# Laying the second merging step of a blocked triangular inverse on two column halves of TensorE

### Which function is being tuned?

```python
def gated_delta_rule(q, k, v, g, beta):
    ...
    decay = jnp.exp(jnp.where(causal, G[..., :, None] - G[..., None, :], -jnp.inf))
    kk = jnp.einsum('bnhcd,bnhmd->bnhcm', kc, kc)
    L = jnp.where(strict, bc[..., None] * kk * decay, 0.0)
    rhs = jnp.concatenate([vc * bc[..., None], kc * (bc * jnp.exp(G))[..., None]], axis=-1)
    sol = lax.linalg.triangular_solve(L, rhs, left_side=True, lower=True, unit_diagonal=True)
    ...

def hybrid_mixer(h, ...):
    z = h @ w_in
    ...
    merged = g_att * (y_att @ w_branch_attn) + g_dn * (y_dn @ w_branch_delta)
    return merged @ w_out

# per layer: x = x + hybrid_mixer(rms_norm(x)); x = x + relu(rms_norm(x) @ w_up)**2 @ w_down
```

### Which lines change?

Blocks 2p and 2p+1 are handled as a pair: their products alternate between output rows 0 to 63 and 64 to 127 of one PSUM bank (two column halves of TensorE), for z and for u. The copies of the even block stay on ScalarE, those of the odd block go to VectorE. `z64` and `u64` are called twice instead of four times and stand in another order with the query slots, the slots of the ring wait for the second signal instead of the fourth, and the two `z32` calls stand on either side of a slot of `gd` instead of ahead of it.

```diff
@@ -292,9 +292,9 @@
                     elif grown == [1]:
                         sp.wait_ge(kv_mm, N_KV)
                     elif grown == [2]:
-                        sp.wait_ge(z6_mm, NB)
+                        sp.wait_ge(z6_mm, 2)
                     elif grown == [3]:
-                        sp.wait_ge(u6_mm, NB)
+                        sp.wait_ge(u6_mm, 2)
                     elif grown == [4]:
                         sp.wait_ge(vtr_mm, NH)
                         sp.wait_ge(own_mm, done("dq"))
@@ -648,6 +648,7 @@
 
             tiles = [(slice(64 * a, 64 * a + 32), slice(64 * a + 32, 64 * a + 64)) for a in range(2)]
             z_of = z_tmp.rearrange("p (q i n) -> p q i n", q=2, i=16)
+            z6 = z_tmp.rearrange("p (q h n) -> p q h n", q=2, h=NH)
 
             def z32(tp):
                 for i in range(16):
@@ -672,27 +673,26 @@
                                   start=i == 0, stop=True, skip_group_check=True)
                 m.then_inc(wb_mm, 1)
 
-            def z64(t):
-                pe.wait_ge(u_ok, 2 + 2 * (t // 2))
-                pe.wait_ge(wb_ok, 1 + t // 2)
-                if t == 0:
-                    pe.wait_ge(pl_ok, 2)
+            def z64(p):
+
+                pe.wait_ge(u_ok, 2 + 2 * p)
+                pe.wait_ge(wb_ok, 1 + p)
+                pe.wait_ge(pl_ok, 2)
                 for h in range(NH):
-                    m = pe.matmul(ps[0:64, (0, 1, 4, 5)[t], C * h:C * h + C], lmat[C:P, t, h, 0:C], tt[C:P, t, h, C:P],
-                                  start=h == 0, stop=True, skip_group_check=True)
+                    for i in range(2):
+                        m = pe.matmul(ps[64 * i:64 * i + 64, 4 * p, C * h:C * h + C], lmat[C:P, 2 * p + i, h, 0:C],
+                                      tt[C:P, 2 * p + i, h, C:P], start=h == 0, stop=True, skip_group_check=True)
                 m.then_inc(z6_mm, 1)
 
-            def u64(t):
-                pe.wait_ge(z6_ok, t + 1)
-                if t == 0:
-                    pe.wait_ge(vt_ok, NH)
-                    pe.wait_ge(pl_ok, 6)
-                if t == 1:
-                    pe.wait_ge(acc_a, ACCS.index("gd") + 1)
-                zv = z_tmp.rearrange("p (q h n) -> p q h n", q=2, h=NH)[0:C, t % 2, :, :]
+            def u64(p):
+
+                pe.wait_ge(z6_ok, 2 * p + 2)
+                pe.wait_ge(vt_ok, NH)
+                pe.wait_ge(pl_ok, 6)
                 for h in range(NH):
-                    m = pe.matmul(ps[0:64, (2, 3, 0, 1)[t], C * h:C * h + C], dinv[0:C, t, h, :], zv[:, h, :],
-                                  start=h == 0, stop=True, skip_group_check=True)
+                    for i in range(2):
+                        m = pe.matmul(ps[64 * i:64 * i + 64, 2 - p, C * h:C * h + C], dinv[0:C, 2 * p + i, h, :],
+                                      z6[0:C, i, h, :], start=h == 0, stop=True, skip_group_check=True)
                 m.then_inc(u6_mm, 1)
 
             def key_rows(t):
@@ -703,8 +703,8 @@
 
             pe.wait_ge(xd_ok, 2)
             z32(0)
+            own_slot("gd", 2)
             z32(1)
-            own_slot("gd", 2)
             pe.wait_ge(conv_ok, N_KV)
             uw32(0)
             value_rows(7)
@@ -713,15 +713,12 @@
             uw32(1)
             query_slot(0)
             z64(0)
+            query_slot(1)
+            u64(0)
             z64(1)
-            query_slot(1)
-            z64(2)
-            z64(3)
-            u64(0)
+            query_slot(2)
+            pe.wait_ge(u_ok, 4)
             u64(1)
-            query_slot(2)
-            u64(2)
-            u64(3)
             pe.wait_ge(z6_ok, NB)
             key_rows(0)
             query_slot(3)
@@ -1119,33 +1116,28 @@
 
             z6 = z_tmp.rearrange("p (q h n) -> p q h n", q=2, h=NH)
 
-            def z6_copy(t):
-                act.wait_ge(z6_mm, t + 1)
-                if t >= 2:
-                    act.wait_ge(u6_mm, t - 1)
-                act.activation(z6[0:C, t % 2], ps[0:64, (0, 1, 4, 5)[t], :].rearrange("p (h n) -> p h n", h=NH),
-                               ACT.Copy).then_inc(z6_ok, 1)
-
-            def u6_copy(t):
-                act.wait_ge(u6_mm, t + 1)
-                act.activation(tt[0:C, t, :, C:P], ps[0:64, (2, 3, 0, 1)[t], :].rearrange("p (h n) -> p h n", h=NH), ACT.Copy,
+            def z6_copy(p):
+                act.wait_ge(z6_mm, p + 1)
+                if p:
+                    act.wait_ge(u6_mm, 1)
+                act.activation(z6[0:C, 0], ps[0:64, 4 * p, :].rearrange("p (h n) -> p h n", h=NH), ACT.Copy).then_inc(z6_ok, 1)
+
+            def u6_copy(p):
+                act.wait_ge(u6_mm, p + 1)
+                act.activation(tt[0:C, 2 * p, :, C:P], ps[0:64, 2 - p, :].rearrange("p (h n) -> p h n", h=NH), ACT.Copy,
                                scale=-1.0).then_inc(u6_ok, 1)
 
             z_copies(0)
+            silu(15)
             z_copies(1)
-            silu(15)
             uw_copies(0)
             value_out(7)
+            uw_copies(1)
             copy_acc("gd", gd)
-            uw_copies(1)
             z6_copy(0)
+            u6_copy(0)
             z6_copy(1)
-            u6_copy(0)
-            z6_copy(2)
             u6_copy(1)
-            z6_copy(3)
-            u6_copy(2)
-            u6_copy(3)
             act.wait_ge(own_mm, done("dq"))
             for half in range(2):
                 act.activation(zq[:, S * half:S * half + S], ps[:, 6 + half, :], ACT.Copy).then_inc(acc_a, 1)
@@ -1396,6 +1388,25 @@
                 dve.wait_ge(ktr_mm, t + 1)
                 dve.tensor_tensor(tail_of[t], heads((4, 0, 4)[t]), cols(tcol[:, 8 * t:8 * t + 8], NH), ALU.mult).then_inc(tk_ok, 1)
 
+            z6 = z_tmp.rearrange("p (q h n) -> p q h n", q=2, h=NH)
+
+            def z6_odd(p):
+
+                dve.wait_ge(z6_mm, p + 1)
+                if p:
+                    dve.wait_ge(u6_mm, 1)
+                dve.tensor_copy(z6[0:C, 1], ps[64:P, 4 * p, :].rearrange("p (h n) -> p h n", h=NH)).then_inc(z6_ok, 1)
+
+            def u6_odd(p):
+
+                dve.wait_ge(u6_mm, p + 1)
+                dve.tensor_scalar(tt[0:C, 2 * p + 1, :, C:P], ps[64:P, 2 - p, :].rearrange("p (h n) -> p h n", h=NH), -1.0, None,
+                                  ALU.mult).then_inc(u6_ok, 1)
+
+            z6_odd(0)
+            u6_odd(0)
+            z6_odd(1)
+            u6_odd(1)
             for t in range(NB - 1):
                 tail_keys(t)
 
```

### What did one profiled run look like?

One profiled execution on the slowest core, in us unless ns is written; L12 is line 12 of the kernel. 1 busy time (PEld: TensorE's weight loads), 2 busy tenths in 40 slices (PEclk: granted clock), 3 DMA queues, 4 the chain that ended last, 5 costly groups with the idle time before them and its releaser, 6 DMA issues.

```text
span 316.6 us, 4717 instructions; the slowest of 8 cores (311.7 to 316.6 us)
## 1 busy us (share of the span) xinstructions
PE 292.5 (92%) x1930; PEld 179.6 (57%) x1930; DVE 154.7 (49%) x312; ACT 119.7 (38%) x214; POOL 47.4 (15%) x31
## 2 busy tenths in 40 slices
PE   0699999999999999999997999998979999999992
PEld 0247786776677666666653577777835433333320
DVE  0841744885767989999960003869442200000001
ACT  1934376259676627433466122345210000000001
POOL 2006433231403032000097100001000000000000
PEclk9999999999999999999999999999999999999999
DMA  7994699972490422579989999869699999999970
GB/s 167 307 291 139 252 347 301 282 271 120 167 352 13 199 99 100 201 240 277 354 278 283 344 342 332 311 201 313 248 308 321 346 354 344 341 351 343 352 299 33
DMA packets 14789, 83.27 MB, mean 263 GB/s; under 512 B 2576, under 2 KB 2864, under 8 KB 6448
## 3 DMA queue, kind: packets, MB, share of 16 engines
q1 hardware_dynamic: 12816, 80.03, 74.4%
q10 hardware_dynamic: 1952, 2.94, 3.3%
HBM read 82.69 MB, written 0.28 MB: 262 GB/s over the span
## 4 chain that ended last, share of the span: by engine, by line
PE 45%; DVE 24%; DMA 18%; ACT 8%; issue 3%; SPq 0%; DVEq 0%; ACTq 0%
DMA arena<-w_own 10%; PE ps L452 9%; PE ps L409 8%; DVE arena L1248 6%; PE ps L464 5%; PE ps L819 4%; DVE arena L1368 4%; DVE arena L1288 3%; DMA arena<-scr_g 3%; DVE arena L1371 3%; DMA arena<-w_kv 3%; PE ps L869 2%; DMA scr_g<-arena 2%; PE ps L749 2%; PE ps L739 2%
## 5 line engine op out<-in xcount | busy, mean ns | idle before, releaser
L452 PE MATMUL ps<-arena 128*64 128x512 f32 x328 | 77.1, 599 | 3.3 <-issue 2.1
L409 PE MATMUL ps<-h_hi,w_hi 128*128 128x512 f32 x128 | 53.4, 417 | 2.0 <-DVE w_lo L1220 2.0
L409 PE MATMUL ps<-h_hi,w_lo 128*128 128x512 f32 x128 | 50.7, 396 | 0.0
L409 PE MATMUL ps<-h_lo,w_hi 128*128 128x512 f32 x128 | 50.7, 396 | 0.0
L452 PEld LDWEIGHTS ps<-arena 128*64 128x64 f32 x328 | 22.1, 136 | 43.2 <-issue 39.7
L1248 DVE SCALAR_TENSOR_TENSOR arena<-ps,arena 128x511 f32<-128x511 f32 (+2 forms) x48 | 35.9, 748 | 12.1 <-ACT arena L919 10.8
L365 POOL TENSOR_TENSOR w_lo<-arena,w_hi 128x1024 fp32r<-128x1024 f32 x11 | 26.5, 2405 | 89.8 <-ACT w_hi L907 89.8
L409 PEld LDWEIGHTS ps<-h_hi,w_hi 128*128 128x128 f32 x128 | 24.5, 192 | 17.2 <-issue 7.2
L409 PEld LDWEIGHTS ps<-h_hi,w_lo 128*128 128x128 f32 x128 | 24.5, 191 | 5.5
L409 PEld LDWEIGHTS ps<-h_lo,w_hi 128*128 128x128 f32 x128 | 24.6, 192 | 4.8 <-issue 0.2
L919 ACT ACTIVATE arena<-ps,arena 128x512 f32<-128x512 f32 x16 | 11.0, 685 | 36.0 <-DVE ps L1237 36.0
(11 more groups left out here) (221 smaller groups left out, 399.7 us busy)
## 6 DMA issues: line engine op xcount, KB each, us to landing
arena<-w_own SPq DMA_DIRECT2D x56, 1024.0 KB, 11.2
late<-w_own SPq DMA_DIRECT2D x9, 1024.0 KB, 13.7
arena<-w_kv SPq DMA_DIRECT2D x16, 512.0 KB, 4.8
arena<-x_t SPq DMA_DIRECT2D x4, 512.0 KB, 9.8
arena<-scr_g ACTq DMA_DIRECT2D x4, 512.0 KB, 11.6
late<-row_params SPq DMA_DIRECT2D x1, 768.0 KB, 7.4
arena<-consts ACTq DMA_DIRECT2D x1, 426.0 KB, 6.6
late<-scr_g ACTq DMA_DIRECT2D x1, 256.0 KB, 10.1
```

Source lines behind the costliest of these rows:

```text
L409: m = pe.matmul(out_ap, lhs[a], rhs[b], start=first and n == 0, stop=last and n == 2)
L452: m = pe.matmul(ps[64 * half:64 * half + 64, ACC_BANK[name], :], lhs(k), w[:, kk, 512 * half:512 * half + 512], start=k == 0, stop=k == to ...
```

### How fast was the old version?

| what | value |
|---|---|
| runs | 318.33 and 342.11 us (median 330.22) |
| profiled execution | 318.4 us, span of the slowest core 316.6 us |
| spans of the cores | 311.7 to 316.6 us |
| granted TensorE clock | 0.993 to 0.999 |
| TensorE busy | 292.5 us, 92% of the span |
| VectorE, ScalarE, GpSimd busy | 154.7, 119.7, 47.4 us |
| moved by DMA | 83.27 MB, mean 263 GB/s |

### Did it help?

New time over old: 0.9929, so faster.

The changed kernel takes 0.9929 of the time of before, with a 95% interval of 0.9896 to 0.9962: about 2.3 us less of some 319 us. Run again on another chip it took 0.9903 (0.9866 to 0.994), about 3.1 us less. In most executions of both kernels the cores of a die ran at a lower clock, which makes the medians over all of them 341.09 us (changed) and 342.04 us (before), while the ratios and the executions called undisturbed here leave those out. The undisturbed executions of the first comparison took 315.63 to 317.9 us, those of before 318.33 to 320.43 us.

What follows compares the result with a forecast made beforehand. The prediction took TensorE to bound the kernel where the change acts: small products from 8 to about 4.3 us save 3.7 us, counted as 3.3 us for possible losses, so 318.4 us becomes 315.1 us, range 311.8 to 318.6 us.

Steps and rivals of the forecast that it cites:

- the small products: Products of the second merging step, between query slots: halving on two column halves, about 8 us to 4.3 us, 3.7 us saved.
- The copies were forecast to stay hidden: Eight copies of z and u, four each on ScalarE and VectorE: hidden behind query slots before and after the change.
- The end was forecast to follow: End of the kernel: TensorE's lead counts only if transfers start earlier, which they can as its recursion frees buffers sooner.
- the idle gaps of DMA: 205 to 210 and 225 to 230 us: DMA 4.6 us idle, both gaps ending when TensorE's recursion frees buffers.
- the last transfer of weights sets the time: At the end: issued at 275.63, 33.17 us to land, with the queue full there.
- the base of the sum: Whole kernel before the change: its profiled execution of 318.4 us, from which 3.3 us were taken.
- the term for what lies ahead of the products: Ahead of the small products: TensorE's unexplained wait of 2.07 us, left in the time.
- the stop of 2.07 us: Ahead of the small products: TensorE waited 2.07 us for nothing that the profile shows.
- The forecast's way to a slower time: Faster bursts of short instructions bring one or two more unexplained stops, lead lost to the queue: about 320.5 us.
- weight loads that don't overlap: In the small products: might lose some of the 3.7 us; with the full queue, reason to count 3.3 us.
- the full queue: Transfers at the end: might lose some of the 3.7 us; with weight loads, reason to count 3.3 us.

### Why was the prediction right in its mechanism and where it missed?

**The main cause is that the 64x64 products of two blocks run beside each other on two column halves of TensorE.** The forecast was that the small products halve as the streamed projections do, from about 8 us to 4.3 us. A burst for two blocks went from 2.0 us to 1.08 us, and the stage, from the first of these products to the first transposed key, from 15.3 us to 11.8 us on average. On cores where no stop fell into it the stage went from 15.0 to 11.3 us, the 3.7 us of the forecast. With the products put on one half again and all else of the change kept, the bursts took 2.00 to 2.04 us and the kernel 1.0037 (0.9974 to 1.01) of the time of before: nothing is left of the gain. The Trainium skill's page TensorEngine Tiling (Array Packing), section Theoretical Speedup, allows up to twofold where a dimension is 64 or less; by that rule the trace's 1.9-fold is nearly all there is.

**The copies were forecast to stay hidden, and the runs agree.** With all eight on ScalarE the stage kept 11.3 to 12.4 us on seven of eight cores and the ratio was 0.994 (0.9887 to 0.9993), not distinguishable from the change's 0.9929 and 0.9903. In the section PSUM Bottleneck that page of the Trainium skill advises both ScalarE and VectorE for the copies; here the run shows no gain from it: a copy takes 0.59 us, and the block of query projections that TensorE works on meanwhile takes 3.64 us.

**The end was forecast to follow, since the idle gaps of DMA would close.** It followed: from the first transposed key on, the time to the second branch is 43.4 us before and after, and from there to the last matmul 78.5 and 78.6 us on average. DMA was busy 0.83 of 200 to 230 us on average before and 0.92 after, so that gaps closed in part. That the last transfer of weights sets the time is too strong, though: it lay on the chain of waits on six of eight cores before, but after the change on one of six undisturbed cores and, in the second profile, on five of eight. On the others the last 96 records of the projections ran some 21 us without a wait, so TensorE and the transfers finish nearly together. The run with the transfers held until after the 32x32 products shows the other side: some 5 us of DMA time thrown away came back as 4.8 us more at the end.

**The step that failed is the base of the sum, 318.4 us, the profiled execution of before.** The forecast took 3.3 us off it and gave 315.1 us, with a range of 311.8 to 318.6 us. One of the two times of before then known was 342.11 us. Over all executions the median of before came out at 342.04 us, so the base was 23.6 us too low for it, and the changed kernel's at 341.09 us, outside the range. What sets those executions apart, in both kernels, is a granted clock of 0.81 to 0.95 on some of their cores. The undisturbed executions, 315.63 to 317.9 us, lie in the range but all above 315.1 us: even among its own kind the base was the low end, as those of before took 318.33 to 320.43 us.

**The saving was a little too large, by the term for what lies ahead of the products.** I forecast 3.3 us less; measured was 0.9929 (0.9896 to 0.9962) of the time of before, 2.3 us less, and on a second chip 0.9903 (0.9866 to 0.994), 3.1 us. The forecast's 0.9896 (315.1 of 318.4) lies at the edge of the first interval and inside the second. The term took the stop of 2.07 us ahead of the products as a constant and left it in. It isn't one: it was 0 to 2.07 us on the eight cores of the profile of before, 0.27 to 2.88 us on six cores after, and 1.14 to 3.28 us when the changed kernel was profiled again. Behind the long ones the clock was at 1.2 GHz for 3.4 or 6.8 us: in that last profile core 0, with a stop of 3.28 us, needed 4.9 us more than core 5, with 1.14 us, from the first 32x32 product to the first product of the stage. On average this stretch took 13.5 us in the profile of before and 15.1 us in that of the change, which takes back 1.6 of the stage's 3.5 us. The time is that of the slowest of eight cores, which in five of the change's six undisturbed executions was one with a clock of 0.985 to 0.988. So a spread larger than the gain, 13.2 to 19.0 us, sits right ahead of it. The forecast's way to a slower time, a further stop of that kind, was near to this, but it had faster bursts as the cause, and that is not shown: the stop comes ahead of them. Nor is it shown that the change makes the stop longer, since of the kernel before there is one profile. The change's new order of the 32x32 products was the suspect: alone in the kernel before it gave 1.0003 (0.9952 to 1.0053) with a mean stop of 1.4 us, and taken out of the change it gave 0.9879 (0.9844 to 0.9915) with a mean stop of 1.4 us too. Whether it costs some tenths of a per cent stays open.

**That 3.3 us came close to the second comparison's 3.1 us is in part luck.** The 0.4 us between the 3.7 us of the products and the 3.3 us forecast were set aside for weight loads that don't overlap and for the full queue. Neither loss is seen: the stage gave 3.7 us where no stop fell into it, and the end took 78.6 us where it had taken 78.5 us. What was lost was lost ahead of the stage, and 0.2 us on average to short stops of 0.40 to 0.95 us in its first burst.

### What carries over to other kernels?

Where TensorE is the limit and a product fills 64 columns or fewer, look for a second independent one for the other half: the gain is the length of the bursts on the chain of waits, not the number of products, and it reaches the end only if what else can set the end, here the transfers of weights, has idle time of its own to give up. A second engine for copies brought nothing here, where a longer job covers them. Take the base of a forecast from all the times that are known, not from the one that was profiled. When a gain is a few us on a kernel timed by the slowest of its cores, compare the stage core by core, and look for a stop of changing length before it.

### What did the runs show of the hardware that I had not expected?

**A stop that belongs to a place in the program, not to its data.** Wherever TensorE stops in the slot of gd, in every profile of every kernel here, it is after the same record, the 967th of the program, in the middle of a slot of weights that has landed, and "issue" stands for it. The page of the profile lists packets of a kind named "instruction". Around the stop on core 0 of the changed kernel (window 167.9 to 169.2 us, packets, MB, share) it has one such packet, of 16 KB, among the weights:

```profile
q1 hardware_dynamic: 83, 0.39, 93.9%
q8 instruction: 1, 0.02, 4.6%
```

The later this packet ends, the longer the stop. All in us, times counted from the first 32x32 product; a choice from the 14 undisturbed cores of both kernels:

```
kernel, core    packet starts   ends   TensorE resumes   stop
before, 2            3.6         4.6          -           none
before, 4            4.1         5.1          -           none
changed, 3           4.9         6.2         7.4          0.27
changed, 1           4.1         6.4         7.7          0.49
before, 1            5.5         6.4         7.9          0.53
before, 3            5.8         6.7         8.2          0.82
changed, 5           5.9         6.9         8.4          1.22
changed, 2           6.5         7.5         9.0          1.78
before, 6            6.9         7.8         9.4          2.07
changed, 0           7.7         8.7        10.1          2.88
```

At the upper clock TensorE comes to this place 7.2 to 7.4 us after the first of those products. In all eight profiles, wherever the stop was over 0.2 us, it resumed 0.8 to 1.6 us after the packet had ended, whether the packet started late or took long (2.3 us instead of about 0.9 us on core 1 of the changed kernel). With other transfers held back the mean stop fell to about 0.5 us, though the packet still started 4.4 to 6.4 us after the first 32x32 product. It fits a load of program code that TensorE waits for; the trace doesn't show what the packet holds, and what sets its start is open. The Trainium skill's page Runtime: NRT & Kernel Launch, section Instruction fetch mechanics, has engines refill their program in blocks of 16 KiB and calls the cost mostly hidden. The size agrees with the trace; the cost doesn't here, with up to 3.28 us behind a run of short 32x32 products.

**The stop costs twice.** With the eleven longest stops, 2.14 to 3.28 us, of all profiles (cores 6 and 7 of the changed kernel left out, whose clock was 0.899) TensorE's clock fell from 2.4 to 1.2 GHz during the stop or within the next ten us or so and stayed there for 3.4 or 6.8 us. With shorter ones it went either way: it fell after one of 1.78 us and one of 2.07 us, but not after two others of 2.07 us nor after any of 1.75 us or less. A query slot took 4.74 and 5.80 us instead of 3.63 us in such a stretch.
